# Two weight splits placed later among the tiles of the embedding stage

### Which function is being tuned?

```
h = x + 0.5 * rmsnorm(swiglu(rmsnorm(x, n_f1_pre), w_f1_gate, w_f1_up, w_f1_down), n_f1_post)
...
gate = jax.nn.sigmoid(rmsnorm(h, n_ple_pre) @ w_ple_gate)
h = h + rmsnorm((p_emb.astype(h.dtype) @ w_ple_proj) * gate, n_ple_post)
```

### What does the change do?

The two high parts move from behind tiles 2 and 3 to behind tiles 4 and 6. The first low part moves from behind tile 2 to behind tile 5, and the second from behind tile 3 to behind the last `y`.

```diff
@@ ScalarE, embedding stage
                     if j:
                         ple_square(L, j - 1)
-                    if j in (2, 3):
-                        split_hi(ahead((L, "ple", 3), j - 1))
+                    if j in (4, 6):
+                        split_hi(ahead((L, "ple", 3), j // 2 - 1))
                 ple_square(L, KT - 1)
                 root_of(L, "y", 3)
@@ VectorE, embedding stage
                     if j:
                         ple_y_of(j - 1)
-                    if j in (2, 3):
-                        split_lo(ahead((L, "ple", 3), j - 1))
+                    if j == 5:
+                        split_lo(ahead((L, "ple", 3), 1))
                 ple_y_of(KT - 1)
+                split_lo(ahead((L, "ple", 3), 2))
                 norm_out(L, 3, 7, (L + 1, 0, 0) if L + 1 < LAYERS else None)
```

### What did one profiled run look like?

How to read it: one execution, slowest core, us unless ns; L and a number is a source line. 1 busy time by engine, 2 the same in 40 slices (tenths; PEclk the granted TensorE clock), 3 DMA queues, 4 the chain that set the end, 5 groups by cost and what they waited for, 6 DMA issues and landing times.

```text
span 1696.2 us, 23710 instructions
## 1 busy us (share of the span) xinstructions
PE 1597.2 (94%) x9796; PEld 1449.8 (85%) x9796; DVE 886.5 (52%) x1303; ACT 593.0 (35%) x832; POOL 498.2 (29%) x395
## 2 busy tenths in 40 slices
PE   7999999997988999999799999999979889999997
PEld 6999996666747999999799999866766589999996
DVE  4855323258454665534676553323674547555345
ACT  4433332221135533334653323321121545332353
POOL 1645101213311355410235540120143024544011
PEclk9999999999779999999989999999987789999998
DMA  8555464261024455455335545535401264554540
GB/s 227 142 150 140 133 160 136 74 160 50 26 81 108 117 150 149 126 168 178 100 96 149 149 123 150 145 105 119 134 26 31 75 149 114 149 150 140 160 134 31
DMA packets 375791, 207.98 MB, mean 123 GB/s; under 512 B 50426, under 2 KB 372900, under 8 KB 375556
## 3 DMA queue, kind: packets, MB, share of 16 engines
q1 hardware_dynamic: 373732, 199.13, 43.4%
q0 software_dynamic: 1664, 5.54, 1.2%
q10 hardware_dynamic: 288, 1.81, 0.3%
HBM read 199.60 MB, written 6.85 MB: 122 GB/s over the span
## 4 chain that ended last, share of the span: by engine, by line
PE 86%; DVE 7%; ACT 3%; issue 1%; DMA 1%; POOL 1%; SPq 0%; POOLq 0%; DVEq 0%
PE ps L1650 19%; PE ps L1651 18%; PE ps L1652 18%; PE ps L1641 12%; PE ps L1837 2%; PE ps L1658 2%; PE ps L1659 2%; PE ps L1662 2%; PE ps L1974 1%; PE ps L1625 1%; DVE slot_lo L1141 1%; PE ps L2009 1%; PE ps L1815 1%; PE ps L1634 1%; PE ps L1991 1%
## 5 line engine op out<-in xcount | busy, mean ns | idle before, releaser
L1141 DVE TENSOR_TENSOR slot_lo<-slot,slot_hi 128x2048 fp32r<-128x2048 f32 (+1 forms) x164 | 333.9, 2038 | 236.0 <-ACT slot_hi L846 236.0
L846 ACT ACTIVATE slot_hi<-slot 128x2048 fp32r<-128x2048 f32 (+1 forms) x164 | 280.2, 1709 | 397.7 <-DMA slot<-in_w_f_up 276.0
L1650 PE MATMUL ps<-u_hi,slot_hi 128*128 128x320 f32 x1344 | 419.0, 312 | 0.0
L1651 PE MATMUL ps<-u_lo,slot_hi 128*128 128x320 f32 x1344 | 414.2, 308 | 0.0
L1652 PE MATMUL ps<-u_hi,slot_lo 128*128 128x320 f32 x1344 | 413.4, 308 | 0.0
L706 POOL TENSOR_TENSOR hidden_tmp<-gate_out,up_out 128x320 f32<-128x320 f32 x88 | 225.6, 2563 | 275.5 <-ACT gate_out L911 275.2
L1652 PEld LDWEIGHTS ps<-u_hi,slot_lo 128*128 128x128 f32 x1344 | 252.4, 188 | 0.0
L1650 PEld LDWEIGHTS ps<-u_hi,slot_hi 128*128 128x128 f32 x1344 | 252.1, 188 | 0.0
L1651 PEld LDWEIGHTS ps<-u_lo,slot_hi 128*128 128x128 f32 x1344 | 251.9, 187 | 0.0
L1651 PE MATMUL ps<-hidden_lo,slot_hi 128*128 128x320 f32 x704 | 217.8, 309 | 0.0
L1652 PE MATMUL ps<-hidden_hi,slot_lo 128*128 128x320 f32 x704 | 217.8, 309 | 0.0
(11 more groups left out here) (297 smaller groups left out, 2120.3 us busy)
## 6 DMA issues: line engine op xcount, KB each, us to landing
slot<-in_w_f_gate SPq DMA_DIRECT2D x88, 512.0 KB, 4.0
slot<-in_w_f_up SPq DMA_DIRECT2D x88, 512.0 KB, 5.3
slot<-in_w_f_down SPq DMA_DIRECT2D x64, 704.0 KB, 4.6
slot<-in_w_in SPq DMA_DIRECT2D x16, 1024.0 KB, 5.3
slot<-in_w_in SPq DMA_DIRECT2D x32, 256.0 KB, 4.3
slot<-in_w_ple_gate SPq DMA_DIRECT2D x8, 1024.0 KB, 5.2
state<-in_state_hgrn SPq DMA_DIRECT2D x8, 512.0 KB, 6.8
slot<-in_w_out SPq DMA_DIRECT2D x16, 256.0 KB, 4.3
```

The lines of the kernel that those rows point to most:

```text
L846: act.activation(hi_of(name), slots[SLOT_OF[name]][:, 0:size_of(name)], ACT.Copy).then_inc(*named(hi_ready, *name))
L1141: dve.tensor_tensor(lo_of(name), slots[SLOT_OF[name]][:, 0:size_of(name)], hi_of(name).bitcast(F32), ALU.subtract).then_inc(*named(lo_read ...
L1650: pe.matmul(bank, hi(k), rhs_hi[k], start=(k == 0), stop=False)
L1651: pe.matmul(bank, hi(k), rhs_lo[k], start=False, stop=False)
```

### What were the times without the change?

| | before |
|---|---|
| median of 3 runs | 1697.92 us (1694.33 to 1701.24) |
| profiled execution, its time | 1698.03 us |
| its span in the trace | 1696.2 us |
| TensorE matmuls busy | 1597.2 us (94%) |
| VectorE busy | 886.5 us (52%) |
| ScalarE busy | 593.0 us (35%) |
| GpSimd busy | 498.2 us (29%) |
| chain that ended last, by engine | PE 86%, DVE 7%, ACT 3% |

### Did it help?

About level: a run takes 0.16% less time than it did.

The changed kernel takes 1696.41 us (median of 20 runs, 1692.93 to 1697.91); the kernel before takes 1699.09 us beside it (20 runs, 1694.33 to 1701.24). The ratio is 0.9984 with an interval from 0.9977 to 0.9991, or 2.7 us less: half of the 5.5 us that were forecast, within 0.5% as expected, and inside the range.

What follows compares the result with a forecast made beforehand. TensorE was taken to wait for the last sum of squares behind the splits; 4.3 us from an earlier sum plus 1.2 us from the clock gave about 5.5 us, so 1692.4 us, range 1688.5 to 1697.0.

Steps and rivals of the forecast that it cites:

- What bounds the end of the stage: End of layer 0's embedding stage: TensorE idles 8.63 us awaiting the last sum of squares, held back 8.2 us by splits.
- Tiles 3 and 4 pass first, and the second low part leaves the chain: Layer 0's embedding stage: these tiles' additions run beside the first split; its pair still delays tile 6's product.
- The sum ready 4.3 us sooner, by one addition of 0.95 us behind tile 6's square: End of layer 0's embedding stage: last sum of squares ready near 843.3 us instead of 847.6.
- walk of the elementwise steps: Timing with the rows' durations: first high part 834.1 to 835.9, its low part to 838.3, second high part to about 841.4.
- The addition that was to run beside the first split: GpSimd in layer 0's embedding stage: additions of tiles 3 and 4 run beside the first split, once those tiles pass first.
- 1.2 us from the clock, for two groups of six matmuls at the full level: TensorE's means of squares: six matmuls take 0.83 us as in layer 1, not 1.44; two groups give 1.2 us.
- the restart as slow as before: TensorE's matmuls after the normalisation should restart slowly as before, so no gain was counted there.
- The second low part ends about when the reciprocal wants VectorE: VectorE, end of layer 0's embedding stage: second low part ends near 844.6 us, about when the reciprocal needs the engine.
- Nothing outside the stage: The whole gain, about 5.5 us or 0.32%, comes once, in layer 0; layer 1 has no next layer to split for.
- strongest way to the other side: Second split's load or late low part delays tile 6's square and the reciprocal, clock falls anyway, time stays at 1699 us.

### Why was the prediction half right?

The main cause of the measured outcome, first. The kernel became 2.7 us faster instead of the forecast 5.5, and only 1.0 to 1.1 us of that lie in the embedding stage that was changed, counted from ScalarE's first root in it (the stage's root) to layer 1's first mean. There the second low part, moved behind the last product, lies beside GpSimd's last addition of squares, and the addition waits it out: 3.0 us instead of 0.9. With that low part reading one operand from PSUM (a stand-in: this kernel leaves out the true low part), equally long and at the same place, the addition took 0.86 us, and the stage came out 4.0 us shorter than before the change instead of 1.1. The rest of the 2.7 us is TensorE's clock outside the stage: layer 1's mixer took 276.7 to 277.0 us in two traces before and 273.9 to 274.1 in three after, at a granted clock of 0.90 instead of 0.88, and among executions with the same mean clock of 0.945 the medians lie only 1.1 us apart.

- **What bounds the end of the stage: right.** TensorE waits for the sum of squares, and that sum stood behind the splits. It came 1.89 us sooner with the change, and TensorE's idle time went from 8.63 to 6.74 us.
- **Tiles 3 and 4 pass first, and the second low part leaves the chain: right.** The chain of waits after the change holds one low part of 2.29 us at the end of layer 0, not two.
- **The sum ready 4.3 us sooner, by one addition of 0.95 us behind tile 6's square: the step that failed.** The prediction's walk of the elementwise steps took each at its length in the trace before and put at nothing what VectorE and GpSimd cost each other side by side; no split ran beside an addition there. Tile 6's addition could start at 16.72 us from the stage's root, 0.4 later than the walk had it, and then took 3.00 us. The 0.4 us fit VectorE's products, two of which on the chain took 0.77 and 0.76 us beside additions instead of 0.48. With the low part behind the reciprocal the addition took 0.86 and the means began at 17.64 us instead of 19.78; with half of the low part left in place it took 1.94 and they began at 18.71. Freed of the collision, the sum came 4.03 us sooner, close to the 4.3 forecast. The addition that was to run beside the first split, tile 4's, took 2.26 us beside it as well, at no cost: GpSimd was idle for 0.93 us before the next.
- **1.2 us from the clock, for two groups of six matmuls at the full level: wrong, even without the collision.** In the changed kernel the clock had fallen when the means began, so they took 1.44 us for six matmuls as before. With the PSUM operand the means began at 17.64 us, and the clock still fell at 18.1 us, where it had fallen at 18.2 before the change: the first six took 1.03 us and the other six 1.42. The 0.4 us won there were lost again after the restart: 4.43 us of lead at layer 1's first matmul, 3.99 at its first mean. Even by the prediction's own times, the sum at 843.3 and the fall near 844.2, there was room at the full level for little more than one group of 0.83 us. In the changed kernel the lead went from 1.89 to 1.07 us, as TensorE restarted sooner and the clock did not return sooner: 5.3 us of matmuls at the low level instead of 3.5. The prediction had the restart as slow as before.
- **The second low part ends about when the reciprocal wants VectorE: right that it does no harm there.** In the changed kernel it ended at 847.87 us and the reciprocal, late itself, came at 851.69. The harm was on GpSimd, an engine that the walk had given nothing to wait for.
- **Nothing outside the stage: wrong.** The second trace before and the third after, of executions that took 1699.69 and 1697.08 us, differ in span by 2.6 us: 0.75 more ahead of the stage, 1.00 less in it, 0.37 more at the end of layer 1's first feed-forward part, 2.75 less in layer 1's mixer, 0.03 more behind it. In the first pair of traces the spans differ by 0.7 us only, because there the kernel before had its short mixer, of 274.03 us, in layer 0. The mixer's gain is why half of the forecast was reached at all: by the stage's 1.1 us alone the time would be near 1698.0 us (an estimate, 1699.09 less 1.1), above the end of the forecast range, 1697.0. As far as the prediction goes, that is luck. The change does no work in the mixer, and why its clock differs stays open. It does go with the kernel: none of 31 executions of the changed kernel has a mean clock under 0.945, 15 of 23 of the kernel before have, and so have all 11 of the kernel with the low part behind the reciprocal. That kernel's stage was 2.6 us shorter still, but layer 1's mixer took 276.68 us again, so that it came out at 1695.66 us beside 1695.33 for the change as it is.

The prediction's strongest way to the other side was that a late second split holds up tile 6's square and the reciprocal, and the clock falls all the same. The clock did fall all the same; the square came 0.4 us late and the reciprocal did not wait for the split. The second split did hold up the sum, but in GpSimd.

### What carries over to other kernels?

When a VectorE instruction with two SBUF operands is moved off the chain, look at what GpSimd does at the new place: taking it out of VectorE's order does not take it out of GpSimd's way, and reading one operand from PSUM did. The run that shows this read a stand-in; a kernel that gets its true operand there, and what that costs, was not tried. Of the kernels with all work kept, the one with half of the low part behind the reciprocal had the lowest median, 1691.94 us in 6 runs. In a kernel of 1.7 ms where a stage of the same instructions comes out 3 us longer or shorter with the clock, judge a change of a few microseconds by the stage, counted from an event ahead of it, and then say which other stage moved the total.

### What did the runs show of the hardware?

A GpSimd addition of 128x320 that reads SBUF took 0.86 us beside VectorE's subtraction of 2.28 us with one SBUF operand, and 1.94 and 3.00 us beside subtractions of 1.22 and 2.28 us with two. Another, begun 0.76 us into a subtraction of 2.29 us with two, took 2.26 us. Beside two operands it ended 0.71 to 0.73 us after VectorE each time: it waited for the instruction rather than running slower. In the changed kernel the addition's record begins at 845.58 us and VectorE's at 845.59, and still it was the addition that waited, so the order of starts that lie this close in a profile does not tell who goes first. In the Trainium skill, the page "SBUF — State Buffer", section "Who interferes with whom", says that a VectorE instruction with two SBUF inputs contends with a GpSimd instruction that reads SBUF, and that one with at most one SBUF input does not, outside VectorE's two-port modes. The traces agree: 1.94 to 3.00 us beside two inputs, 0.86 us beside one.

The trace of the kernel before already held what reads as the reverse, with GpSimd first. GpSimd's and VectorE's timelines there:

```profile
843.47 4.16 POOL L697 TENSOR_TENSOR sumsq<-sumsq,sq 128x320 f32<-128x320 f32 x4 [4.55 <-ACT sq L889]
```

```profile
843.21 0.48 DVE L1578 TENSOR_TENSOR y<-ple_emb,gate_out 128x320 f32<-128x320 f32 x1
843.61 0.49 DVE L1583 TENSOR_TENSOR gate_in<-ps,r_pre 128x320 f32<-128x320 f32 x1
844.01 0.75 DVE L1578 TENSOR_TENSOR y<-ple_emb,gate_out 128x320 f32<-128x320 f32 x1
844.69 0.48 DVE L1583 TENSOR_TENSOR gate_in<-ps,r_pre 128x320 f32<-128x320 f32 x1
845.09 1.82 DVE L1578 TENSOR_TENSOR y<-ple_emb,gate_out 128x320 f32<-128x320 f32 x2
```

Once the additions run, a product `y` with two SBUF operands takes 0.75 us, and two take 1.82 us, instead of 0.48 each. `gate_in`, with one operand from PSUM, stays at 0.48 to 0.49 us beside the same additions. It cost nothing there, because the additions themselves were the limit, but instructions of the same form and unequal length were the sign to look for before a longer one was moved to the same place.

A shorter idle time did not shorten the low stretch after the restart in step. Read as a mix of the two levels, the clock came back 31.6 to 31.8 us from the stage's root in all five traces of the kernel before and the changed kernel, though TensorE restarted at 28.3 us in the one and at 26.4 in the other. In the other three it came back at 28.2 to 28.4 us, with restarts at 23.90 (PSUM operand; 0.59 on average from 854 to 856 us), 24.45 (low part behind the reciprocal) and 25.38 (half of it there). So the low stretch was 3.3 to 3.5 us before the change, 5.2 to 5.3 after it, and 4.5, 3.8 and 2.9 in these three, with idle times ahead of the means of 8.63, 6.74, 4.60, 4.60 and 5.67 us.
